# Reordering VectorE's work in the first mixer: folds between matmuls, divisions before rotations, squares before divisions

**Trace summary.** How to read it: one execution, slowest core, us unless ns; L and a number is a source line. 1 busy time by engine, 2 the same in 40 slices (tenths; PEclk the granted TensorE clock), 3 DMA queues, 4 the chain that set the end, 5 groups by cost and what they waited for, 6 DMA issues and landing times. The chain is left out here.

```text
span 1630.7 us, 22858 instructions
## 1 busy us (share of the span) xinstructions
PE 1540.8 (94%) x9558; PEld 971.8 (60%) x9558; DVE 670.0 (41%) x1346; ACT 314.6 (19%) x721; POOL 47.4 (3%) x58
## 2 busy tenths in 40 slices
PE   5999988999999999989999999999999999899995
PEld 2774634654444446865546556776678888655553
DVE  1496775556655433441211116345533321611112
ACT  2121143321221100110011013234312211100001
POOL 0000000000000000020000021000000000000000
PEclk8999999999999999989999999999999999899998
DMA  9575401514524459379999986432115378799997
GB/s 363 194 235 178 144 30 46 130 37 171 181 91 171 142 176 352 141 213 392 411 387 393 403 351 219 130 103 65 40 39 168 117 258 309 293 419 426 412 408 290
DMA packets 128103, 368.09 MB, mean 226 GB/s; under 512 B 14509, under 2 KB 91607, under 8 KB 107260
## 3 DMA queue, kind: packets, MB, share of 16 engines
q1 hardware_dynamic: 118588, 344.86, 57.1%
q10 hardware_dynamic: 5392, 10.99, 2.2%
q0 software_dynamic: 4016, 10.72, 1.8%
HBM read 355.90 MB, written 12.98 MB: 226 GB/s over the span
## 5 line engine op out<-in xcount | busy, mean ns | idle before, releaser
L1295 PE MATMUL ps<-hT,ring 128*128 128x512 f32 (+1 forms) x768 | 260.3, 488 | 1.4 <-ACT arena L1769 1.4
L1168 PE MATMUL ps<-hT,ring 128*128 128x512 f32 (+1 forms) x544 | 209.9, 539 | 0.0
L1295 PEld LDWEIGHTS ps<-hT,ring 128*128 128x128 f32 x768 | 144.0, 190 | 108.5 <-issue 99.0
L1171 PE MATMUL ps<-ring,hT 128*128 128x256 f32 (+1 forms) x832 | 175.9, 368 | 7.1 <-DVE arena L2078 5.6
L1171 PEld LDWEIGHTS ps<-ring,hT 128*128 128x128 f32 x832 | 148.0, 192 | 37.8 <-issue 20.2
L1168 PEld LDWEIGHTS ps<-hT,ring 128*128 128x128 f32 x544 | 101.6, 191 | 95.8 <-issue 90.6
L1312 PE MATMUL ps<-arena,ring 128*128 128x512 f32 (+1 forms) x384 | 133.2, 487 | 0.0
L1458 PE MATMUL ps<-ring,arena 128*32 128x128 f32 (+2 forms) x1216 | 110.8, 343 | 7.5 <-issue 3.9
L1312 PEld LDWEIGHTS ps<-arena,ring 128*128 128x128 f32 x384 | 72.2, 190 | 50.8 <-issue 46.0
L1458 PEld LDWEIGHTS ps<-ring,arena 128*32 128x32 f32 (+2 forms) x1216 | 67.8, 128 | 48.2 <-issue 31.3
L1458 PE MATMUL ps<-arena 128*32 128x128 f32 (+1 forms) x1264 | 91.6, 328 | 0.7 <-DVE arena L2376 0.7
(11 more groups left out here) (298 smaller groups left out, 1547.4 us busy)
## 6 DMA issues: line engine op xcount, KB each, us to landing
ring<-in_w_in SPq DMA_DIRECT2D x54, 1024.0 KB, 6.2
ring<-in_w_ada SPq DMA_DIRECT2D x48, 1024.0 KB, 5.3
arena<-in_w_exp_down SPq DMA_DIRECT2D x18, 2048.0 KB, 18.9
arena<-in_w_exp_up SPq DMA_DIRECT2D x15, 2048.0 KB, 16.7
ring<-in_w_exp_down SPq DMA_DIRECT2D x14, 2048.0 KB, 17.5
ring<-in_w_exp_gate SPq DMA_DIRECT2D x12, 2048.0 KB, 18.3
ring<-in_w_exp_up SPq DMA_DIRECT2D x12, 2048.0 KB, 16.5
hT<-in_w_exp_gate SPq DMA_DIRECT2D x10, 2048.0 KB
```

Source lines behind the costliest of these rows:

```text
L1168: last = pe.matmul(ps[:, bank, 0:tok.stop - tok.start], w[:, k, at:at + width], hT[:, k, tok], start=(k == 0), stop=(k == KD - 1))
L1171: last = pe.matmul(ps[:, bank, 0:width], hT[:, k, P * tok:P * (tok + 1)], w[:, k, at:at + width], start=(k == 0), stop=(k == KD - 1))
L1295: last = pe.matmul(ps[:, 0, lo:TOK], kview(n)[:, k, P * (m % 2):P * (m % 2 + 1)], hT[:, k, lo:TOK], start=(k == 0), stop=(k == KD - 1))
```

**Timings so far.**

| what | before |
| --- | --- |
| time, median of 3 runs | 1627.43 us (1626.67 to 1628.9) |
| profiled execution | 1632.41 us, span 1630.7 us |
| TensorE busy, mean granted clock | 1540.8 us (94%), 0.98 |
| VectorE busy | 670.0 us (41%) |
| VectorE busy from 80 to 120 us | 38.47 of 40 us |
| TensorE busy and granted clock, 120 to 160 us | 36.03 of 40 us, 0.96 |
| the same, 160 to 200 us | 39.44 of 40 us, 0.99 |
| the same, 200 to 240 us | 33.95 of 40 us, 0.96 |
| the same, 240 to 280 us | 36.09 of 40 us, 0.96 |
| the same, 280 to 320 us | 37.19 of 40 us, 1.00 |
| one square, start of its first instruction to the start of what follows | 211.69 to 214.78 us |

**Task.**

```python
sh1, sc1, g1, sh2, sc2, g2 = adaln(c, w_ada[l], b_ada[l])     # silu(c) @ w_ada + b_ada, 1024 x 6144
hx = modulate(rms_norm(x, norm_mix_g[l]), sh1, sc1)
aq, ak, av, bq, bk, bv, cq, ck, cv, cg, gates = split_heads(hx @ w_in)
aq, ak, bq, bk = (apply_rope(t, cos, sin) for t in (aq, ak, bq, bk))
...
# c: retention; b: local (window) attention with a sink; a: differential attention
p = jax.nn.softmax(jnp.concatenate([s_sink, s_ctx, s_win], axis=-1), axis=-1)   # b
...
y = ((of - mu) * lax.rsqrt(var + EPS))                        # normalisation of c's output
y = ga * (oa @ w_branch[0]) + gb * (ob @ w_branch[1]) + gc * (oc @ w_branch[2])
```

**Patch.** The folds of a column tile, set at its end before, go into a list from which one is taken after every fourth k step of the jobs that follow. The list also carries the `ada_sum` and the `modulation` of a finished group, behind an entry `pause` that no engine acts on. For the first layer's b units, a `square` that stood behind a unit's division now stands in front of it, right behind `exps`. And where a rotation lies between a b unit's `exps` and its division, the division is put in front of the rotation. No instruction is added or removed.

```diff
--- before.py
+++ after.py
@@ -576,6 +576,7 @@
             q_cols = TOK - P * first_tile(l)
             us = lambda n: max(n / 512 * 0.858, 0.224)
             stream, at = [], 0.0
+            to_fold = []
 
             def add(cost, *entry):
                 nonlocal at
@@ -588,6 +589,9 @@
                     for entry in ahead if k == KD - 1 else ():
                         add(0, *entry)
                     add(us(tok.stop - tok.start if form == "T" else width), "job", i, k)
+                    if to_fold and k % 4 == 3:
+                        cost, *entry = to_fold.pop(0)
+                        add(cost, *entry)
 
             begins, ada = {}, iter(range(DIRECT, ADA_TILES))
             if l == 0:
@@ -635,14 +639,11 @@
                 if 2 <= n < 2 + RT_H:
                     add(0, "table", n - 2)
                 if l == 0:
-                    for g in range(1, ADA_GROUPS):
-                        if ada_after(n - 2) < KD * (g + 1) <= ada_after(n - 1):
-                            add(1.75, "ada_sum", 0, g)
-                            add(0, "modulation", 0, g)
                     for _ in range(ada_after(n) - ada_after(n - 1)):
                         j = next(ada)
-                        for cnd in folded_conds(0, j // KD):
-                            add(0, "fold", 0, j, cnd)
+                        to_fold += [(0, "fold", 0, j, cnd) for cnd in folded_conds(0, j // KD)]
+                        if j % KD == KD - 1:
+                            to_fold += [(0, "pause"), (1.75, "ada_sum", 0, j // KD), (0, "modulation", 0, j // KD)]
                     if n == W_IN_TILES - 3:
                         add(0, "store_mods", 0)
             b_begins, a_begins = begins[IN_ORDER.index(BQ // COLS)], begins[IN_ORDER.index(AQ // COLS)]
@@ -689,19 +690,31 @@
                 after.setdefault(nc + nb + DA_H * (i + 1) + 1, []).append(("square", 0, t))
             after[nc + nq[l]].append(("roots", 2))
             after[nc + nb + na + 1] += [("roots", 0)] + [("norm", 0, t) for t in range(first_tile(l), NT)]
+            ahead = range(nc, nc + nb) if l == 0 else ()
             steps = []
             for n, t in enumerate(when):
                 end = when[n + 1] if n + 1 < len(when) else t + 9
                 steps.append((t, ("unit", n)))
                 if n < nc + nb + na:
-                    steps += [(min(t + 1.7, end), ("exps", n)), (min(t + 3.8, end), ("divide", n))]
+                    steps.append((min(t + 1.7, end), ("exps", n)))
+                if n in ahead:
+                    steps += [(min(t + 1.7, end), entry) for entry in after.pop(n, [])]
+                if n < nc + nb + na:
+                    steps.append((min(t + 3.8, end), ("divide", n)))
                 steps += [(min(t + 3.8, end), entry) for entry in after.get(n, [])]
             plan = []
             for entry, t in stream:
                 while steps and steps[0][0] <= t:
                     plan.append(steps.pop(0)[1])
                 plan.append(entry)
-            return plan + [entry for _, entry in steps]
+            plan += [entry for _, entry in steps]
+            for n in ahead:
+                first, last = plan.index(("exps", n)) + 1, plan.index(("divide", n))
+                turned = [m for m in range(first, last) if plan[m][0] == "job" and plan[m][2] == KD - 1
+                          and jobs[l][plan[m][1]][6] in ("rope", "bk")]
+                if turned:
+                    plan.insert(turned[0], plan.pop(last))
+            return plan
 
         plans = [mixer_plan(l) for l in range(DEPTH)]
```

**Outcome.** Change in run time: +0.27%.

The changed kernel took 1634.57 us, median of 7 runs, against 1628.9 us before, median of 7 runs: a ratio of 1.0027, 95% interval 1.0015 to 1.004. The ratios here are taken over all runs and not from the two medians, whose quotient is 1.0035. The forecast was 1616.5 us. The profiled execution took 1636.25 us, with a span of 1634.5 us.

A forecast was written before the change was run, and what follows sets the result against it. The prediction took TensorE to bound the first mixer, waiting 14.4 us on VectorE's order. It summed 10 us of waits regained plus 2 of clock minus 1 of new waits to 11 us, giving 1616.5 us, between 1610 and 1623.

The forecast's parts named there:

- folds spread one at a time: First mixer, VectorE: single folds of about 2.3 us fit its exponentials' idle time, regaining the 3.4 us and first division's wait.
- squares in front of divisions: First mixer's units: little gain, as a 3.1 us square against up to 2.59 us idle delays the division half a microsecond or more.
- divisions in front of rotations: First mixer, VectorE's queue: moving divisions ahead of rotations removes most of the other waits for divided rows.
- new waits: At the moved sum or behind a fold ahead of a mask: should cost about 1 us.
- the first term of the sum: First mixer: of 14.4 us that TensorE waits for divided rows and an output's copy, about 10 us come back.
- The other two terms: First mixer: 2 us of clock loss behind long waits come back, and new waits cost about 1 us.
- the clock: Matmuls behind three long TensorE waits: stalls cost 3 us of clock, of which 2 us come back.
- the first division's 2.38 us: First b unit: TensorE's wait for the first division, which single folds in VectorE's idle time were to take back.
- The sentence on the way to slower: First b units: four folds (9.1 us) and four squares (6 us) make 15 us of waits against 12 recovered: 1630.7 us; slower 0.03.

**Why the prediction was wrong.**

The prediction held that folds spread one at a time would fit into VectorE's idle time, that squares in front of divisions would matter little, that divisions in front of rotations would win back most waits, and that new waits would cost 1 us: 11 us gained, 1616.5 us. Measured were 1634.57 us against 1628.9 before, a ratio of 1.0027.

The step that failed is the first term of the sum, that of the 14.4 us that TensorE waited for divided rows (11.0) and for an output's copy (3.4) about 10 would come back. 2.3 us did: the 3.4 us went, and the waits for divided rows rose to 12.1 us. The other two terms failed as well: the new waits came to 6 us net instead of 1, and the clock lost time instead of giving 2 us back.

**Main cause: a fold and a square in front of the same division.** VectorE works its queue in the order of the program, so everything that stands ahead of a division delays it, ready or not: in the kernel before it stood idle for 3.42 us at a rotation, and the division behind it started at 229.89 us, though its exponentials had ended at 226.49 us. The prediction weighed each piece of added work by itself against the 2.59 us in which VectorE waits for the exponentials at one unit: a fold of 2.35 us fits, a square of 3.1 us is half a microsecond too long. That gap was the first unit's alone. ScalarE loaded an activation table in it, and at the second unit, without a load, VectorE idled for 1.31 us; no later local unit shows more than 1.68 us. The kernel before, VectorE at the first two units and ScalarE's load at the first:

```profile
204.40 0.16 DVE L2155 TENSOR_TENSOR st<-st 128x2 f32<-128x2 f32 x1 [2.59 <-ACT st L1740]
...
210.76 0.16 DVE L2155 TENSOR_TENSOR st<-st 128x2 f32<-128x2 f32 x1 [1.31 <-ACT st L1740]
```

```profile
201.89 1.28 ACT L1737 ACT_TABLE_LOAD   x1 [20.37 <-DVE st L2141]
```

At the third unit VectorE went from a rotation and other work straight to the division, without a gap. In the changed kernel a fold and a square together, 5.4 us, stood in front of the divisions of the second and third local attention units. TensorE, which needs the divided rows for its transposes, waited 4.20 and 4.97 us there. With the squares put back those two waits were 1.10 and 1.88 us; with the folds put back 0 and 3.70 us. With nothing altered but three folds, put from in front of a division to right behind it, they were 2.22 and 1.48 us, the stretch over the first ten local units took 84.8 us instead of 89.8, and the kernel took 1626.2 us, no longer slower than the kernel before (0.9987, 0.9971 to 1.0004). Of the 8.4 us between the two medians the profiled executions put 5.0 us into that stretch. Against the kernel before the stretch looks almost unchanged (89.8 us, 89.0 before) because divisions in front of rotations, alone, shorten it to 84.6 us: the fold and the square took all of that back. Neither part alone makes the kernel slower: with only the folds spread it took 1628.9 us (0.9996), with squares and divisions moved but no fold 1625.2 us (0.9977).

**New waits: put at 1 us, in truth 6.3 us ahead of the local units, where 0.3 us stood before.** From 80 to 120 us VectorE was busy for 38.47 of 40 us in the kernel before, so that a spread fold has hardly any idle time to fill there; it only stands before something else. At one column tile it stood before a table of the retention. VectorE's timeline in the changed kernel, then ScalarE's:

```profile
97.66 2.34 DVE L2025 SCALAR_TENSOR_TENSOR arena<-ring,cond,arena 128x2048 f32<-128x2048 f32 x1
99.91 1.94 DVE L2064 TENSOR_TENSOR arena<-arena 128x768 f32<-128x768 f32 x2
101.89 0.96 DVE L2065 TENSOR_TENSOR ret_tab<-arena 128x768 f32<-128x768 f32 x1
```

```profile
102.88 1.76 ACT L1714 ACTIVATE arena<-arena,loggam 128x768 f32<-128x768 f32 x2 [11.97 <-DVE ret_tab L2065]
104.66 1.28 ACT L1728 ACT_TABLE_LOAD   x1
105.95 0.66 ACT L1728 ACTIVATE arena<-ps 128x256 f32<-128x256 f32 x2
```

The table ended 2.9 us later than before, 2.3 us of it the fold (ScalarE's powers behind it started at 102.88 us, at 100.02 us before), ScalarE's powers and its load of another activation table followed, and the copies out of PSUM that TensorE waited 2.57 us for came last. The Trainium skill, "ScalarE: Activation LUTs", section "What ACT_TABLE_LOAD costs", gives about 1283 ns for such a load; the 1.28 us here agree. At the bv columns three folds of 2.3 us stood between VectorE's copies of short jobs, and TensorE waited 2.83 and 0.94 us. VectorE's timeline there, in the changed kernel:

```profile
183.39 4.62 DVE L2025 SCALAR_TENSOR_TENSOR arena<-ring,cond,arena 128x2048 f32<-128x2048 f32 x2
187.92 0.28 DVE L2091 COPY arena<-ps 128x128 f32<-128x128 f32 x1
188.12 2.34 DVE L2025 SCALAR_TENSOR_TENSOR arena<-ring,cond,arena 128x2048 f32<-128x2048 f32 x1
```

These three waits are 6.3 us. With the folds spread over the bq columns alone, and squares and divisions moved, none of the three came and the kernel took 1620.8 us (0.9949, 0.9931 to 0.9966), still 4 us above the forecast. That run also took the folds away from the local units' divisions, so it does not price the three waits by themselves.

**The clock: its cost was seen, but it counted the other way.** Behind both long waits TensorE ran at half clock at first. Stretches of the changed kernel (bounds, length, busy time of PE, PEld, DVE, ACT and POOL, granted clock, DMA share, GB/s), ahead of the 4.20 us wait, behind it, and behind the 4.97 us wait:

```profile
209.00:214.00 5.00, 5.00 (x15) 2.20 (x12) 4.86 (x10) 0.98 (x5) 0.00 (x0) 1.00 0.29 73
...
219.40:223.00 3.60, 3.59 (x10) 1.78 (x11) 1.59 (x6) 0.38 (x1) 0.00 (x0) 0.54 0.00 0
...
233.20:236.50 3.30, 3.30 (x10) 1.81 (x11) 1.57 (x7) 0.38 (x1) 0.00 (x0) 0.52 0.64 213
```

A share of 1.00 is 2.4 GHz, and 0.52 to 0.54 is 1.2 GHz for nearly the whole stretch. The Trainium skill, "TensorE: Matmul & The Clock Gate", section "What's actually happening", says that the array's clock follows how busy it has been, between these two levels; the stretches agree. In 3.6 us at 0.54 the array does the work of 1.9 us at full clock, so that by this estimate the 4.20 us wait cost some 1.7 us more than its length. The granted clock was 0.96 from 80 to 128 us (1.00 before), 0.96 from 128 to 195 us (0.97), 0.92 from 195 to 240 us (0.96) and 1.00 from 240 to 300 us (0.97). Length times the missing share gives an estimate of about 8 us lost against about 5.5 before: instead of 2 us back, some 2.5 us more went.

**What held.** The folds of the bq columns freed the c units' outputs, as foreseen: the 3.4 us wait behind a set of four folds went, and so did the first division's 2.38 us. Divisions in front of rotations, alone, took the kernel to 1624.6 us (0.9974, 0.9954 to 0.9995): the 3.06 us wait went, though others of 1.94 and 2.09 us came at later units. So they did not remove most of the waits for divided rows: of 11.0 us 8.3 stayed, and 7.1 us were left in the best of the seven kernels, the one with three folds put behind the divisions. TensorE's waits for divided rows with the divisions alone moved (total, times, longest):

```profile
PE ps L1235 <- DVE arena L2173: 8.3, 6, 2.4
```

That squares ahead of divisions gain little by themselves was right (1625.2 us with them, 1624.6 without, no fold spread). And what is gained or lost here reaches the end: the eight kernels differ by 12.7 us at the transposes of the tenth local unit (277.5 to 290.2 us) and by only 2.2 us in what their median times hold beyond it. The sentence on the way to slower named the right cause, folds and squares beside the first local units, but gave slower a chance of only 0.03. Its own terms, 15.1 us of new waits against 12 recovered from 1627.43 us, make 1630.5 us and not 1630.7.

**What stays open.** The times at which the first local unit's scores and the tenth's transposes start come from one profiled execution each, and the bv columns ran at different clocks in executions of the same order there: a stretch of it ran at a granted clock of 0.52 in the changed kernel and at 1.00 in the one with the folds behind the divisions, and the first local unit's scores came at 198.0 to 198.4 us in three kernels and at 200.4 us in the changed one. So of the 5.1 us lost ahead of the local units about 2 us may be that execution's own. The kernel before gives no firmer time to compare with: with the divisions alone moved, and with the folds put back, the same order ran up to the cg columns, and TensorE began its long run of matmuls there at 101.4 and 101.5 us, at 103.6 us in the kernel before. The table of the retention and the copies of bv were not set right one at a time.

**What to carry to other kernels.**

When small work is moved into an in-order engine's idle time, measure the gap at each place and add up everything that now stands in it, instead of weighing each piece against one gap: 2.35 us and 3.1 us each nearly fitted into the 2.59 us of the first unit, but at the second the gap was 1.31 us and at the third there was none, and together they made TensorE wait 4.20 and 4.97 us. Put the urgent instruction first and the filler right behind it, so that it delays only what is due later: that alone brought 1634.6 us down to 1626.2 us. A burst of fillers is not bad as such: broken up, it lands in front of every small copy and table that stood safely on either side of it, so spread it only where a wait was seen behind it.

**What the runs showed of the hardware.**

A wait need not be long to cost clock. In the kernel with the folds behind the divisions, the stretch after the 2.22 us wait ran at half clock (the columns are those of the stretches above):

```profile
215.10:220.00 4.90, 4.86 (x11) 2.39 (x12) 3.68 (x7) 0.95 (x3) 0.00 (x0) 0.50 0.00 0
```

The same length does not always end alike. With the squares put back, matmuls ran at full clock behind a wait of 1.88 us; with only the folds spread, the stretch soon after a wait of 1.89 us at the same unit fell to 0.62. After the 2.38 us wait at the first local unit of the kernel before, twelve matmul records took the usual 5.42 us; after the same wait with the divisions alone moved they took 6.95 us, at 0.60. The three stretches in that order, squares put back, only folds spread, divisions alone:

```profile
223.40:228.00 4.60, 4.56 (x22) 2.06 (x26) 4.34 (x11) 0.39 (x1) 0.00 (x0) 1.00 0.99 312
...
224.20:228.70 4.50, 4.50 (x12) 1.68 (x10) 3.19 (x9) 1.10 (x5) 0.00 (x0) 0.62 0.89 304
...
206.00:210.00 4.00, 4.00 (x8) 1.81 (x7) 2.64 (x9) 1.15 (x6) 0.00 (x0) 0.60 0.00 0
```

What decides between the two is not shown here; the wait's length alone does not.
